# All gathers of an expert stage in front of its first block

### What does this kernel compute?

```python
def _moe_swiglu(h, router_w, router_b, w_gate, w_up, w_down):
    hf = h.reshape(bsz * seq, d)                      # 256 x 1024
    probs = jax.nn.softmax(hf @ router_w + router_b, axis=-1)
    top_p, top_i = lax.top_k(probs, 2)
    top_p = top_p / jnp.sum(top_p, axis=-1, keepdims=True)
    gates = jnp.sum(jax.nn.one_hot(top_i, 8) * top_p[..., None], axis=1)
    out = jnp.zeros_like(hf)
    for e in range(8):                                # width of an expert: 3584
        out = out + gates[:, e:e + 1] * _swiglu(hf, w_gate[e], w_up[e], w_down[e])
```

### Which lines change?

All seven gathers and the turn of the gate rows are issued on TensorE ahead of the first block, and ScalarE takes them in the same order; none stands between the experts of the first round. The turn then waits for all seven copies, not for four. `GATHERS` is 7.

```diff
             def spread_turn():
                 pe.wait_ge(spread_ready, 1)
-                pe.wait_ge(hg_ready, 4)
+                pe.wait_ge(hg_ready, GATHERS)
...
             pe.wait_ge(htm_ready, 4)
-            gather(0)
-            gather(1)
+            for g in range(GATHERS):
+                gather(g)
+            spread_turn()
             pe.wait_ge(items_ready, 1)
             upto = blocks_upto(pe)
             for rnd in range(ROUNDS):
                 for e in range(EXPERTS):
                     at = expert_at(rnd, e)
-                    if rnd == 0 and e:
-                        for g in GATHER_AT[e]:
-                            gather(g)
-                        if e == 3:
-                            spread_turn()
...
-            take_gathered(0)
-            take_gathered(1)
+            for g in range(GATHERS):
+                take_gathered(g)
+            act.wait_ge(spread_psum, 1)
+            copy(reps, PS[:, 4:6, :].rearrange("p b n -> p (b n)")).then_inc(reps_ready, 1)
             act.wait_ge(items_ready, 1)
             upto = blocks_upto(act)
             for e in range(EXPERTS):
-                for g in GATHER_AT[e] if e else ():
-                    take_gathered(g)
-                if e == 3:
-                    act.wait_ge(spread_psum, 1)
-                    copy(reps, PS[:, 4:6, :].rearrange("p b n -> p (b n)")).then_inc(reps_ready, 1)
```

More of the change, by code:

```diff
@@ L40 @@
 GATHERED = [-(-n * BLK // SLOT) for n in UPTO]
-GATHER_AT = [range(GATHERED[e - 1] if e else 0, GATHERED[e]) for e in range(EXPERTS)]
 GU, DN = 4, 2
```

### Where does the old version spend its time?

One profiled execution on the slowest core, in us unless ns is written; L12 is line 12 of the kernel. 1 busy time (PEld: TensorE's weight loads), 2 busy tenths in 40 slices (PEclk: granted clock), 3 DMA queues, 4 the chain that ended last, 5 costly groups with the idle time before them and its releaser, 6 DMA issues.

```text
span 1678.0 us, 43908 instructions
## 1 busy us (share of the span) xinstructions
PE 1521.7 (91%) x19378; PEld 1148.5 (68%) x19378; DVE 366.3 (22%) x1008; ACT 163.4 (10%) x380; POOL 145.3 (9%) x230
## 2 busy tenths in 40 slices
PE   4998999999997999699999889879899989988996
PEld 2885788888886977666657557557556656656665
DVE  2715220210104411411134311111111111111112
ACT  2003101111102011101000000000000000000000
POOL 0000043033000010000010000000000000000000
PEclk9999999999997589699999999999999989999998
DMA  9847485665447534038997997997998997997960
GB/s 387 363 150 302 175 328 193 261 233 191 176 167 285 183 118 150 1 151 325 420 419 320 421 419 319 419 420 304 420 420 331 412 420 327 413 419 313 409 260 26
DMA packets 67960, 493.88 MB, mean 294 GB/s; under 512 B 7536, under 2 KB 7792, under 8 KB 7920
## 3 DMA queue, kind: packets, MB, share of 16 engines
q1 hardware_dynamic: 65232, 475.03, 70.3%
q10 hardware_dynamic: 2592, 16.73, 2.4%
HBM read 478.10 MB, written 13.63 MB: 293 GB/s over the span
## 4 chain that ended last, share of the span: by engine, by line
PE 76%; DMA 17%; DVE 3%; issue 1%; SPq 1%; ACT 1%; POOLq 0%; POOL 0%; ACTq 0%; DVEq 0%
PE PS L696 25%; PE PS L387 19%; DMA ring<-in_expert_stream 16%; PE PS L705 11%; PE PS L546 5%; PE PS L365 3%; PE PS L611 1%; PE PS L754 1%; PE PS L601 1%; PE PS L355 1%; PE PS L372 1%; PE PS L675 1%; SPq L330 1%; DMA arena<-in_positions 1%; PE PS L594 1%
## 5 line engine op out<-in xcount | busy, mean ns | idle before, releaser
L696 PE MATMUL PS<-ring,arena 128*32 128x256 f32 x9856 | 583.7, 387 | 84.1 <-DMA ring<-in_expert_stream 72.6
L696 PEld LDWEIGHTS PS<-ring,arena 128*32 128x32 f32 x9856 | 371.0, 112 | 269.7 <-issue 84.5
L991 DVE TENSOR_TENSOR arena<-arena,PS 128x128 f32<-128x128 f32 (+2 forms) x299 | 108.7, 364 | 992.4 <-ACT arena L950 567.8
L387 PE MATMUL PS<-arena,ring 128*128 128x256 f32 x1408 | 314.7, 384 | 3.6 <-ACT arena L920 1.8
L387 PEld LDWEIGHTS PS<-arena,ring 128*128 128x128 f32 x1408 | 269.5, 192 | 45.4 <-issue 7.9
L705 PE MATMUL PS<-ring,arena 128*32 128x256 f32 x4928 | 297.0, 379 | 0.9 <-DVE arena L1363 0.9
L705 PEld LDWEIGHTS PS<-ring,arena 128*32 128x32 f32 x4928 | 182.9, 110 | 84.1 <-DVE arena L1363 1.4
L1486 POOL COPY arena<-arena 128x256 f32 x153 | 61.5, 402 | 854.3 <-PE PS L696 805.6
L950 ACT ACTIVATE arena<-PS 128x128 f32<-128x128 f32 x154 | 43.1, 280 | 844.1 <-PE PS L696 844.1
L769 ACT ACTIVATE arena<-PS 128x512 f32<-128x512 f32 (+3 forms) x110 | 63.2, 588 | 334.6 <-PE PS L387 68.1
L546 PE MATMUL PS<-arena,ring 128*128 128x256 f32 x352 | 80.1, 387 | 0.0
(11 more groups left out here) (177 smaller groups left out, 657.7 us busy)
## 6 DMA issues: line engine op xcount, KB each, us to landing
ring<-in_expert_stream SPq DMA_DIRECT2D x336, 1024.0 KB, 15.8
ring<-in_dense_stream SPq DMA_DIRECT2D x105, 1024.0 KB, 6.2
ssm_scratch<-arena ACTq DMA_DIRECT2D x12, 1024.0 KB, 4.3
ring<-ssm_scratch SPq DMA_DIRECT2D x12, 1024.0 KB, 17.1
arena<-in_xt ACTq DMA_DIRECT2D x1, 1024.0 KB, 13.9
arena<-in_ssm_small ACTq DMA_DIRECT2D x1, 1024.0 KB, 21.3
out_t<-arena ACTq DMA_DIRECT2D x1, 1024.0 KB, 3.9
consts<-in_consts ACTq DMA_DIRECT2D x1, 670.5 KB, 9.4
```

The source lines that it names most:

```text
L387: mm = pe.matmul(PS[:, bank, j * T:(j + 1) * T], w[:, c, j * P:(j + 1) * P], moving[:, c, :], start=(c == 0), stop=(c == NC - 1))
L696: mm = pe.matmul(PS[32 * q:32 * q + 32, 0, 0:256], hbuf[:, c * BLK:(c + 1) * BLK], w[:, q * 256:(q + 1) * 256], start=(c == 0), stop=(c == ...
L991: return dve.tensor_tensor(o_, a, b, op)
```

### How fast was the old version?

| what | value |
|---|---|
| time, median of 3 runs | 1669.02 us (1667.14 to 1678.98) |
| profiled execution: its own time | 1679.84 us |
| profiled execution: its span | 1678.0 us |
| TensorE matmul busy | 1521.7 us (91%) |
| chain that ended last: TensorE | 76% |
| chain that ended last: DMA | 17%, of it expert weights 16% |
| gate and up products (L696) | 583.7 us busy, 84.1 us idle before them, 72.6 of it ended by an expert weight transfer |
| down products (L705) | 297.0 us busy, 0.9 us idle before them |
| gathers (L675) | 29.2 us busy, 4.3 us idle before them |

### What was predicted before the run?

The first round was taken as bound by TensorE at first, then by the weight stream. 20.5 us added minus 15.2 taken away leaves 5.3; 1669.0 + 5.3 = 1674 us, range 1665 to 1682 us.

### Faster or slower?

About level: a run takes 0.49% more time than it did.

The kernel with all gathers in front takes 1682.49 us (median of 20 runs, 1675.47 to 1703.68), the kernel before 1674.78 us beside it (20 runs, 1667.14 to 1680.12). The ratio is 1.0049 with a 95% interval of 1.003 to 1.0068: 8.2 us slower, between 5.0 and 11.4. The run of 1703.68 us fell in a slower state of the chip and is left out of the ratio.

A forecast was written before the change was run, and what follows sets the result against it.

The forecast's parts named there:

- The step about the front: Ahead of the first block: five more gathers, the turn and one exposed ScalarE copy delay it by 20.5 us.
- The step about the point that counts: At the third expert's last gate and up product: 15.2 us removed before it, so weights free 5.3 us later.
- The step that the later gathers bring nothing: Behind the third expert's last gate and up product: removing two gathers (5.8 us each) and turn (1.2) saves nothing.
- had TensorE set the end of the first round: First round's end: if set by TensorE, 27.9 us removed against 20.5 added, time 1661.6 us; no separate chance given.
- the sum 1669.0 + 5.3: Whole kernel: base time 1669.0 us plus the 5.3 us later end of the full weight stream, giving 1674 us.
- later rounds start from the first round's wait and move with it: Rounds after the first: they start from TensorE's wait for weights and shift with it, by 5.3 us.

### Why was the prediction right in its mechanism and low in its time?

**The main cause.** The change is 8.2 us slower (5.0 to 11.4) because it moves TensorE work from a stretch in which TensorE waits for weights anyway to one in which the weight stream waits for TensorE. At the start of the expert stage the ring of 14 pieces is full and nothing is loaded until blocks are done; every microsecond in front of the first block holds the stream back. From about the third expert's last gate and up product on, the stream runs full (419 to 422 GB/s) and TensorE is ahead of it; there a gather between experts costs nothing. By 134 us from the first gather, the stream has moved 2.5 MB less than in the kernel before, which at its 420 GB/s is 6.1 us. The trace shows both sides: the first block starts 20.4 us later; 5.8 us of that are left when the third expert frees its weights; and behind that point TensorE's waits for weights grow from 3.0 to 14.7 us, which takes back nearly all of the 12.8 us that gathers 5 and 6 and the turn had needed. Moving only those three to the front made the kernel 12.4 us slower (7.4 to 17.6); leaving only those three in place made it 1.7 us faster (6.5 faster to 3.3 slower), some 9.9 us less than with all in front, and these two intervals don't overlap.

The Trainium skill, Perfetto Trace Analysis, section Optimization Strategy, says that the most contended engine can change over time and that such regimes may gain from being interleaved. The trace agrees in the reverse direction: the kernel before had interleaved them, and the change undid it at a cost of 5.8 us at the point where the regime turns.

**The step about the front: right, in part by luck.** It was said that the front delays the first block by 20.5 us; measured 20.4. But two errors cancel: the five more gathers lengthened that stretch by 16.8 us (27.05 against 10.27), not by 18.4, and the pause before the first block, which the prediction took as unchanged, was 1.4 us longer (4.71 us against 3.35).

**The step about the point that counts: right, 0.5 us short.** It was said that 15.2 of these 20.5 us come back before the third expert frees its weights, which leaves 5.3; the trace has 5.8, since the first block took 5.54 us instead of 4.95. TensorE's wait for the second expert's down weights in the second round ended 6.2 us later.

**The step that the later gathers bring nothing: right.** It was said that the last two gathers and the turn leave a stretch in which TensorE only comes to its wait for weights earlier; had TensorE set the end of the first round, the change would have gained 7.4 us. With the weight transfers halved, so that the stream no longer binds, the same change does gain, 3.6 us in one trace of each kernel from the first gather to the end of the stage (medians 1577.57 against 1581.11 us, with ranges that overlap); with the stream as it is it loses.

**The step that failed: the sum 1669.0 + 5.3.** Its base was the median of three runs that spread over 12 us (1667.14 to 1678.98). With 20 runs the kernel before stands at 1674.8 us, 5.8 us higher, and that alone lifts 1674 to 1680. The profiled execution had hinted at it with 1679.84 us, though that turned out to be the second slowest of the 20. The forecast range up to 1682 us was drawn around the low base, and the measured 1682.5 us lies 0.5 us above it. The term itself, 5.3 us, was small by 2.9 us against the measured 8.2, though within its interval of 5.0 to 11.4.

**What the later rounds add, and what stays open.** It was said that later rounds start from the first round's wait and move with it. In the profiled pair the shift doesn't stay at 6.2 us: at the same wait (for the second expert's down weights) it is 8.2 to 10.5 us in the third to the seventh round, and 7.2 at the end of the stage. The traces show what moves it. In the four kernels with full transfers, a round from this wait to the next one of its kind took 129.9 to 130.8 us where the gate and up product right behind the wait took 3.66 us (14 rounds), and 131.8 to 133.6 us where it took 5.29 or 5.35 (6 rounds). In the two such products of which the clock was read, it was at 0.68 and at 1.00. The kernel before had a slow one in two of its rounds, the one with all gathers in front in two others, so a single trace's end carries 2 to 3 us of chance. Why the product behind this wait is slow in one round and not in another stays open. The interval of the measured 8.2 us holds both the 6.2 and the 7.2 us of the traces.

### What carries over to other kernels?

Before work is pulled together into one place, ask at each old place who waits for whom there: work between blocks is free where a weight stream is the limit, and work at the start of a ring-fed stage costs its full length, because a full ring loads nothing. A moved piece is to be judged by the last point ahead of which the stream still has idle time; what it frees behind that point only lengthens the wait for weights. For effects of half a per cent, the median of three runs is no base, and two traces are compared from a common event inside them, not from their start.

### What did the runs show of the hardware that was not expected?

The start of the expert stage differed between traces by about as much as the change costs: the first gather began between 684.8 and 693.2 us in six traces, one for each kernel, with the same code ahead of it. The window from 560 to 600 us shows where; here is TensorE's mean granted clock there, first of the kernel before, then of the one after:

```profile
560.00:600.00 40.00, 40.00 (x218) 35.34 (x218) 4.11 (x9) 1.79 (x3) 0.00 (x0) 0.50 0.39 148
```

```profile
560.00:600.00 40.00, 40.00 (x305) 35.43 (x305) 4.63 (x10) 3.67 (x5) 2.52 (x1) 0.64 0.43 151
```

Before, TensorE stayed at the lower of its two levels (1.2 GHz) for all of these 40 us and did 218 products; after, it was at the upper level for part of them and did 305. The three traces with 0.50 came to the first gather at 693.1 to 693.2 us, the three with 0.64 to 0.67 at 684.8 to 687.1. Of the kernel before and the one after, each is in one group with full transfers and in the other with halved ones, so it isn't the change that decides.

The clock was also low behind pauses. In the window of the first block with all gathers in front and halved weights, TensorE ran at 0.58 of the full clock after a pause of 4.63 us, and at 1.00 in the next block:

```profile
728.10:734.27 6.17, 6.17 (x64) 3.11 (x64) 0.00 (x0) 1.18 (x1) 0.00 (x0) 0.58 0.00 0
735.15:738.81 3.66, 3.66 (x68) 2.67 (x72) 0.20 (x1) 0.00 (x0) 0.00 (x0) 1.00 0.02 4
```

A pause as long as that of the kernel before (3.4 us) left the first block at 3.66, 4.95 or 6.39 us in three kernels, so the pause's length alone doesn't tell the cost.

The weight stream held 419 to 422 GB/s over 64 us and more, from HBM into one core. The Trainium skill, DMA: Bandwidth & Descriptors, section Bandwidth, measures 425 GB/s for a transfer of 16 MB by a single core, which this agrees with. The 358 GB/s that it gives there for each core when both cores of an HBM domain stream is not shown by any run here, since only one core works.
